# Sums over later keys as two float32r passes on split softplus terms, with the norm's vectors loaded after the last head

**Profile.** The page is one execution under the profiler, slowest core; times in us unless marked ns, Lnnn a source line. Parts: engine busy times, 40 slices in busy tenths (PEclk is TensorE's granted clock), DMA queues, the critical chain, the costliest instruction groups (busy, mean ns, idle before and its releaser), DMA issues.

```text
span 1462.5 us, 16286 instructions
## 1 busy us (share of the span) xinstructions
PE 1263.9 (86%) x5785; PEld 1000.8 (68%) x5785; DVE 992.5 (68%) x1036; ACT 746.1 (51%) x893; POOL 107.6 (7%) x153
## 2 busy tenths in 40 slices
PE   8999998798387999999849999999847799999970
PEld 7878776476366888888647778757645688888850
DVE  2234243466568888888484887867666888888857
ACT  3133233341245777777425565736223577777740
POOL 0001001101200000000030000000020000000003
PEclk9999998999589999999989999999957899999995
DMA  8421110001667999999941211000066799999934
GB/s 300 134 77 58 59 68 30 0 0 34 253 229 278 388 411 395 409 410 375 313 157 35 81 58 58 29 29 0 1 244 244 271 369 405 404 403 401 393 138 172
DMA packets 99215, 296.73 MB, mean 203 GB/s; under 512 B 6964, under 2 KB 33588, under 8 KB 99158
## 3 DMA queue, kind: packets, MB, share of 16 engines
q1 hardware_dynamic: 87638, 254.01, 46.5%
q0 software_dynamic: 6912, 25.17, 4.6%
q10 hardware_dynamic: 4608, 16.78, 2.8%
HBM read 272.87 MB, written 23.07 MB: 202 GB/s over the span
## 4 chain that ended last, share of the span: by engine, by line
PE 71%; DVE 14%; ACT 6%; issue 3%; POOL 2%; DMA 2%; ACTq 1%; SPq 0%; POOLq 0%; DVEq 0%
PE ps L1429 20%; PE ps L1430 19%; PE ps L1431 19%; DVE wl L1154 3%; ACT wh L710 3%; PE ps L1484 2%; PE ps L1610 2%; ACT arena L698 2%; DVE wl L1004 1%; PE ps L1523 1%; PE ps L1507 1%; POOL arena L558 1%; DVE stats L979 1%; POOL rstd L501 1%; PE ps L1496 1%
## 5 line engine op out<-in xcount | busy, mean ns | idle before, releaser
L1154 DVE TENSOR_TENSOR xl<-ring,xh 128x2048 fp32r<-128x2048 f32 x128 | 292.5, 2285 | 26.9 <-ACT xh L710 26.6
L710 ACT CAST xh<-ring 128x2048 fp32r<-128x2048 f32 x128 | 244.1, 1909 | 41.0 <-PE ps L1431 39.8
L1154 DVE TENSOR_TENSOR wl<-ring,wh 128x2048 fp32r<-128x2048 f32 x64 | 146.6, 2291 | 60.5 <-ACT wh L710 58.9
L1429 PE MATMUL ps<-xh,xgTh 128*128 128x512 f32 x376 | 154.3, 410 | 25.9 <-DVE xl L1154 15.6
L710 ACT CAST wh<-ring 128x2048 fp32r<-128x2048 f32 x64 | 122.3, 1910 | 65.6 <-PE ps L1431 47.6
L1430 PE MATMUL ps<-xh,xgTl 128*128 128x512 f32 x376 | 150.0, 399 | 0.0
L1431 PE MATMUL ps<-xl,xgTh 128*128 128x512 f32 x376 | 149.8, 398 | 0.0
L1429 PE MATMUL ps<-xh,wh 128*128 128x512 f32 x288 | 116.3, 404 | 3.8 <-DVE wl L851 3.6
L1431 PE MATMUL ps<-xl,wh 128*128 128x512 f32 x288 | 113.2, 393 | 0.0
L1430 PE MATMUL ps<-xh,wl 128*128 128x512 f32 x288 | 113.1, 393 | 0.0
L1429 PE MATMUL ps<-wh,xh 128*128 128x256 f32 (+1 forms) x256 | 92.1, 360 | 21.1 <-DVE wl L1004 15.8
(11 more groups left out here) (236 smaller groups left out, 2576.0 us busy)
## 6 DMA issues: line engine op xcount, KB each, us to landing
ring<-in_l_moe_w_in SPq DMA_DIRECT2D x128, 1024.0 KB, 7.2
ring<-in_l_moe_w_out SPq DMA_DIRECT2D x64, 1024.0 KB, 7.1
ring<-in_l_w_in SPq DMA_DIRECT2D x22, 1024.0 KB, 5.6
near<-arena ACTq DMA_DIRECT2D x32, 512.0 KB, 6.7
ring<-in_l_w_o SPq DMA_DIRECT2D x10, 1024.0 KB, 4.7
ring<-in_l_mem_wkv SPq DMA_DIRECT2D x4, 1024.0 KB, 9.5
rows<-xrow SPq DMA_DIRECT2D x8, 512.0 KB, 11.0
xrow<-in_x SPq DMA_DIRECT2D x4, 512.0 KB, 5.2
```

The lines of the kernel that those rows point to most:

```text
L710: a.copy(wq_h[q % 3], ring[:, slot_of(n), :]).then_inc(wq_a, 1)
L1154: v_.tensor_tensor(wq_l[q % 3], ring[:, slot_of(n), :], wq_h[q % 3].bitcast(F32), ALU.subtract).then_inc(chunks_used, 1)
L1429: t_.matmul(dst, hi, moving_hi, start=first, stop=False)
```

**Timings so far.**

- median of 3 runs: 1461.39 us (1460.21 to 1467.57)
- the profiled execution: its time, its span: 1464.33 us, 1462.5 us
- TensorE matmuls busy (PE): 1263.9 us, 86%
- VectorE busy (DVE): 992.5 us, 68%
- ScalarE busy (ACT): 746.1 us, 51%
- GpSimd busy (POOL): 107.6 us, 7%
- share of TensorE in the chain that ended last: 71%
- ScalarE copy of 1,024 columns to a float32r half (L608), mean: 1047 ns
- VectorE subtraction of 1,024 columns for the low half (L851), mean: 1221 ns

**Task.**

```python
z = jnp.einsum('bqhd,bkhd->bhqk', qb.astype(F32), kf.astype(F32)) * scale
valid = key_pos[None, :] < q_pos[:, None]
log_keep = jnp.where(valid, jax.nn.log_sigmoid(-z), 0.0)
a = jnp.where(valid, jnp.exp(z + lax.cumsum(log_keep, axis=3, reverse=True)), 0.0)
return jnp.einsum('bhqk,bkhd->bqhd', a, vf.astype(F32))
```

**Modification.** The softplus terms are split into `soft_h` (ScalarE, rounded to float32r) and `soft_l` (VectorE, the difference). The constant matrices become float32r, and every fp32 matmul of `later_sums` becomes two float32r matmuls, one on each half. `soft_h` takes the place of the norm's vectors `lnp` in SBUF, so the first load of those vectors moves from the start of the kernel to after the last head's sums. The order of memory is kept by placeholders.

```diff
@@ -129,10 +129,13 @@
         mqT = sb("mqT", [P, 2, S])
         kTm = sb("kTm", [P, 2, 2, MEM])
         vm = sb("vm", [P, 2, MT, MEM])
-        lnp = sb("lnp", [P, 2, D])
+        with nc.sbuf_tensor("lnp", [P, 2, D], F32) as lnp:
+            pass
+        soft_h = sb("soft_h", [P, 1280], F32R)
+        sb("lnp_rest", [P, 2 * D - 1280])
         ident = sb("ident", [P, P])
-        neg_tri = sb("neg_tri", [P, P])
-        neg_one = sb("neg_one", [P, P])
+        neg_tri = sb("neg_tri", [P, P], F32R)
+        neg_one = sb("neg_one", [P, P], F32R)
         ones = sb("ones", [P, P])
 
         before = sb("before", [P, P], BF16)
@@ -186,7 +189,9 @@
         pad_h, pad_l = sb("pad_h", [P, 2, HP], F32R), sb("pad_l", [P, 2, HP], F32R)
         diag_h, diag_l = sb("diag_h", [P, DIAGS, P], F32R), sb("diag_l", [P, DIAGS, P], F32R)
         CONV_AT = 4 * HP + 2 * DIAGS * P
-        sb("arena_rest", [P, 8960 - CONV_AT])
+        sb("arena_gap", [P, 6144 - CONV_AT])
+        soft_l = sb("soft_l", [P, 1280], F32R)
+        sb("arena_rest", [P, 8960 - 7424])
 
         def part(start, *shape):
             size = 1
@@ -268,6 +273,7 @@
         dg_a, tap_mm, cv_v = sem("dg_a"), sem("tap_mm"), sem("cv_v")
         mu_mm, mu_v, yc_v, sq_a, var_mm, var_v, lnv_a, rsb_v, z_v, mix_a = (
             sem(n) for n in ("mu_mm", "mu_v", "yc_v", "sq_a", "var_mm", "var_v", "lnv_a", "rsb_v", "z_v", "mix_a"))
+        soft_h_a, soft_l_v = sem("soft_h_a"), sem("soft_l_v")
         out_done = sem("out_done")
 
         block = ctx.enter_context(nc.Block())
@@ -370,7 +376,6 @@
                 sp.dma_start(rw[:, :, :], router_w.rearrange("(k p) e -> p k e", p=P)).then_inc(small_in, 16)
                 for t in range(TT):
                     sp.dma_start(rb[:, t, :], router_bias.partition_broadcast(P)).then_inc(small_in, 16)
-                load_ln(0)
 
             def moe_loads(layer):
                 base = BASE_MOE[layer]
@@ -437,6 +442,9 @@
                 for c in range(CW):
                     n = BASE_WO[layer] + c
                     load(n, ring_rows(n), w_o[layer].rearrange("(c k p) n -> c p k n", k=PIECE, p=P)[MIX_ORDER[c * PIECE] // PIECE])
+                if layer == 0:
+                    sp.wait_ge(c_mm, TT * HEADS)
+                    load_ln(0)
                 moe_loads(layer)
                 overflow(layer)
 
@@ -452,7 +460,7 @@
             g = nc.gpsimd
             own = Order(pool, g_order)
             own.mark(g.memset(ident[:, :], 0.0))
-            own.mark(g.memset(neg_tri[:, :], -1.0))
+            own.mark(g.memset(neg_tri[:, :].bitcast(F32), -1.0))
             own.mark(g.memset(before[:, :], 1.0))
             own.wait()
             g.affine_select(out=ident[:, :], in_=ident[:, :], compare_op=ALU.not_equal, fill=1.0, base=0,
@@ -461,7 +469,7 @@
                             pattern=[[-1, P]], channel_multiplier=1).then_inc(consts, 1)
             g.affine_select(out=before[:, :], in_=before[:, :], compare_op=ALU.is_gt, fill=0.0, base=0,
                             pattern=[[1, P]], channel_multiplier=-1).then_inc(consts, 1)
-            g.memset(neg_one[:, :], -1.0).then_inc(consts, 1)
+            g.memset(neg_one[:, :].bitcast(F32), -1.0).then_inc(consts, 1)
             g.memset(ones[:, :], 1.0).then_inc(consts, 1)
             g.memset(minus_half[:, :], -0.5).then_inc(consts, 1)
             g.memset(ones_b[:, :], 1.0).then_inc(consts2, 1)
@@ -633,6 +641,12 @@
                     a.copy((pT4 if half else probs)[:, :, m * P:(m + 1) * P], ps[:, b, :].rearrange("p (k n) -> p k n", k=4)).then_inc(mt_a, 1)
 
 
+            def soft_high(h, r):
+                o, n = blk(TT - 1 - r)
+                act.wait_ge(soft_v, TT * h + r + 1)
+                act.wait_ge(soft_g, TT * h + r + 1)
+                a.copy(soft_h[:, o:o + n], soft[:, o:o + n]).then_inc(soft_h_a, 1)
+
             def log_terms(h):
                 for r in range(TT):
                     _, n = blk(TT - 1 - r)
@@ -640,6 +654,9 @@
                     a.activation(lt[:, r % 2, 0:n], lt[:, r % 2, 0:n], ACT.Exp, scale=-1.0).then_inc(e_a, 1)
                     act.wait_ge(e_a, TT * h + r + 1)
                     a.activation(lt[:, r % 2, 0:n], lt[:, r % 2, 0:n], ACT.Ln, bias=1.0).then_inc(l_a, 1)
+                    if r >= 1:
+                        soft_high(h, r - 1)
+                soft_high(h, TT - 1)
 
             def stick_weights(h):
                 for r in range(TT):
@@ -897,9 +914,18 @@
                         mem_turned(0, m)
                     if r >= 1:
                         soft_out(h, r - 1)
+                    if r >= 2:
+                        soft_low(h, r - 2)
                     if m is not None and r == TT - 1:
                         mem_out(0, m)
                 soft_out(h, TT - 1)
+                soft_low(h, TT - 2)
+                soft_low(h, TT - 1)
+
+            def soft_low(h, r):
+                o, n = blk(TT - 1 - r)
+                dve.wait_ge(soft_h_a, TT * h + r + 1)
+                v_.tensor_tensor(soft_l[:, o:o + n], soft[:, o:o + n], soft_h[:, o:o + n].bitcast(F32), ALU.subtract).then_inc(soft_l_v, 1)
 
             def soft_out(h, r):
                 kb = TT - 1 - r
@@ -1476,13 +1502,14 @@
 
                 for r in range(TT):
                     kb = TT - 1 - r
-                    pe.wait_ge(soft_g, TT * h + r + 1)
-                    pe.wait_ge(soft_v, TT * h + r + 1)
+                    pe.wait_ge(soft_h_a, TT * h + r + 1)
+                    pe.wait_ge(soft_l_v, TT * h + r + 1)
                     for other in range(TT - 1, kb - 1, -1):
                         o, n = blk(other)
                         at = (other - kb) * P
-                        ins = t_.matmul(ps[:, 2 + kb, at:at + n], (neg_tri if other == kb else neg_one)[:, :], soft[:, o:o + n],
-                                        start=False, stop=True, skip_group_check=True)
+                        for part_of in (soft_h, soft_l):
+                            ins = t_.matmul(ps[:, 2 + kb, at:at + n], (neg_tri if other == kb else neg_one)[:, :], part_of[:, o:o + n],
+                                            start=False, stop=True, skip_group_check=True)
                     ins.then_inc(c_mm, 1)
 
             def weigh(h):
```

**Predicted.** TensorE was taken to set the pace in heads 0 to 5; sums falling from 4.34 to 2.40 us save 1.94 us per head, 11.6 us over six, giving 1450 us, between 1446 and 1459.

**After the run.** Run time went down by 0.74%.

The changed kernel takes 1452.98 us (median of 7 runs, 1447.59 to 1453.66) against 1463.17 us for the kernel before (7 runs, 1457.39 to 1467.57): 10.2 us less, a ratio of 0.9926 with a 95% interval of 0.9904 to 0.9948. The profiled execution took 1453.05 us.

What follows compares the result with a forecast made beforehand.

Steps and rivals of the forecast that it cites:

- TensorE is the limit there: Heads 0 to 5 of the stick-breaking mixer: TensorE sets the pace almost without gap; shorter sums save 1.94 us per head.
- the added copies and subtractions fit: Each head: four ScalarE copies and four VectorE subtractions, some 1.5 us each; the final pair, 0.6 us each, should fit.
- the moved load costs nothing: Load of the norm's vectors: they are loaded long before their use; no time was counted for it.
- Heads 6 and 7: There the memory attention's softmax and transposes run beside the sums; no gain was counted.
- The mis-sized term: Sums over later keys: a 128-column float32r matmul costs about 0.066 us if the trend holds, within 2.40 us a head.
- The case of a smaller gain: Sums: a 128-column float32r pass takes fp32's 0.217 us; 3.61 us a head, 0.73 us saved, 1457 us; no separate chance.
- The slower case: Besides that, 3 us of copies and subtractions run serially into the sums, 2 us late per head: 1469 us; slower, chance 0.07.
- 40 float32r matmuls a head: Sums of one head: 20 fp32 matmuls taking 4.34 us would be replaced by 40 float32r matmuls.

**Why the prediction was right, and which term was off.**

The main cause of the measured gain is TensorE's time in the sums over later keys. In heads 0 to 5 TensorE sets the pace, and a head's sums went from 4.34 us to 2.77 us. Six times 1.57 us are 9.4 us of the 10.2 us by which the median fell (1463.17 to 1452.98 us). The gain lies in the matmuls of 256 columns and more: one of 128 columns took 0.22 us in fp32, and the two float32r matmuls in its place take 0.22 us too. From head 0's weighted values to head 5's the chain shrank from 125.08 to 117.22 us, five times 1.57.

- That TensorE is the limit there was right, and shown: with the low half's matmuls left out, the same stretch shrank again by 6.96 us, five times the 1.39 us by which each head's sums grew shorter.
- That the added copies and subtractions fit was right: with the split made and waited for, but the sums left in fp32, the stretch took 125.12 us against 125.08. In head 5, the tightest of heads 0 to 5, the last low half is ready 1.28 us before its block is read. VectorE and ScalarE are each busy 12 us more without TensorE waiting in these heads.
- That the moved load costs nothing was right: that move alone gave a ratio of 0.9996 (0.9965 to 1.0027), and the vectors land some 44 us before the norm reads them (270.78 + 5.6 against 320.14).
- Heads 6 and 7, where the attention to memory runs beside the sums, were counted as nothing, and in the two profiled executions that is what they gave: 9.89 us ahead at head 5's weighted values, 9.91 us at head 7's. So close a match is luck. The sums of head 6 shrank from 6.51 to 5.42 us, but the memory attention's transposes behind them took 1.54 us in place of 0.89. In head 7 the copy and subtraction are now what the maximum over the memory scores waits for, some 0.7 us after the scores (267.40 to 268.09). With the sums' matmuls in another order, or six of them widened, the stretch from head 5's weighted values to head 7's took 55.13 and 55.05 us in one execution each, in place of 57.56.
- The mis-sized term was the float32r matmul of 128 columns. The forecast took 0.066 us from the trend of 256 and 512 columns and came to 2.40 us a head; it took 0.11 us, so that 8 x 0.11 + 6 x 0.12 + 4 x 0.174 + 2 x 0.227 = 2.75 us, with 2.77 measured. Six heads times 0.37 us are 2.2 us of the 11.6 us forecast. The price does not come from the columns: streaming six of these matmuls at 256 columns lengthened the sums by 0.03 us only, and an order with other neighbours left them at 2.77 us. It fits the weight load that each of them has. A fixed price for any pair of load and matmul does not fit: 16 bf16 matmuls of two columns with a load each took 0.60 us in all, at a granted clock of 0.50. No run changed the load alone, so the load as the cause is argued and not shown.
- The Trainium skill, page "TensorE: Matmul & The Clock Gate", section "LDWEIGHTS (loading the stationary operand)", gives a load's time as its columns divided by 1.2 in nanoseconds, which makes, by estimate, 107 ns for 128 columns. The spacing in the trace agrees: among the 128-column matmuls of the changed kernel the loads start at 188.02, 188.13 and 188.24, though each is recorded as 0.19 us long.
- The case of a smaller gain, a 128-column float32r pass as dear as fp32's 0.217 us (1457 us), did not come: one pass costs half of that, and the two passes together as much as the fp32 matmul. The slower case, copies and subtractions that run late into the sums, fell with the split made alone.
- The prediction also counted 40 float32r matmuls a head in words, as the trace records each fp32 matmul as two entries; there are 20, and its sum was made with 20.

The forecast was 11.6 us less than 1461.39 us, the median of three runs; measured were 10.2 us less than 1463.17 us, the median of seven. The matmuls of 128 columns took 2.2 us from the forecast gain, and 0.8 us came from outside the sums of heads 0 to 5 and made up for part of it, which is luck. Of the profiled executions' 11.3 us (1462.5 to 1451.2), 9.9 were gained by the end of the mixer and 1.4 behind it, where nothing was changed; single executions of one kernel lie up to 12 us apart, so no cause is given for that part. The spread goes with the granted clock: of 19 runs of the kernel before, ten with 0.918 to 0.921 took at least 1463.69 us, and nine with 0.926 to 0.930 at most 1461.48 us. A median moves by several us with the share of each: with the split alone it came out 5 us lower, but at a clock of 0.925 and more the two kernels took 1457.88 and 1458.20 us. What decides this clock stays open. The stretch from head 0's weighted values to head 5's had a clock of 1.00 before and after, so its 7.86 us do not depend on it.

**What to carry to other kernels.**

Where an engine sets the pace over a stretch, a shorter operation on it is paid one for one, and work moved to two engines with time to spare is free as long as its last piece is ready before the block that reads it; measure the stretch between two fixed points of the chain, which here agreed to 0.04 us between kernels whose times spread by 12 us. When a matmul is narrow and each has its own weights, price it by the pace of the weight loads and not by its columns. Here two float32r matmuls of 128 columns cost what the one fp32 matmul did (2 x 0.11 against 0.217 us), so splitting them bought nothing, while by these prices one of 512 columns goes from 0.87 us (4 x 0.217) to 0.45 us (2 x 0.227).

**What the runs showed of the hardware.**

- Back-to-back float32r matmuls of 128 columns with a weight load each start 0.11 us apart, those of 256 columns 0.12 us: the second 128 columns are nearly free.
- An fp32 matmul took 1.70 ns a column (4.34 us for 2,560 columns), a float32r matmul of 256 or 512 columns under 0.5 ns a column (0.12 and 0.227 us). Two float32r matmuls replace one in fp32 in little more than half the time from 256 columns on (0.24 against 0.44 us), and in the same time for 128 (0.22 us).
- Inside a run of such matmuls single matmul starts mislead: after a wide matmul the first gap reads 0.06 us (187.91 to 187.97) and a later one 0.17 us (188.30 to 188.47, a matmul of 256 columns). The starts of the weight loads are nearly even there (0.10 to 0.12 us), so the pace is read from them and from the sum over the group, 2.77 us.
- Less work for TensorE can lower its granted clock in the next stretch: with the low half's matmuls out it was 0.70 in place of 0.82 from head 5's weighted values to head 7's, and 3.7 of 7.9 us gained went back there.
